# Sums of squares for the norm: seven of eight tiles added up on GpSimd, two products with ones on TensorE in place of eight

## The edit

A new function `sum_pool` lets GpSimd add the squares of tiles 1 to 6 to those of tile 0, in place, one after the other. `sum_pe` multiplies that sum and the squares of tile 7 by ones, two products where there were eight, both behind the last run of the stage. The seven norms behind an MLP or an output projection are changed, the one of the setup is not. A function without a caller (`wo_wide_pe`) is dropped.

```diff
+        def sum_pool(pool, squares):
+
+            for k in range(1, KT - 1):
+                pool.wait_ge(sem("sq_ready"), base("sq_ready") + k + 1)
+                if k > 1:
+                    pool.wait_ge(sem("sq_added"), base("sq_added") + k - 1)
+                nc.gpsimd.tensor_tensor(squares[:, 0], squares[:, 0], squares[:, k], ALU.add).then_inc(sem("sq_added"), 1)
+
+        def sum_pe(pe, squares):
+
+            pe.wait_ge(sem("sq_added"), base("sq_added") + KT - 2)
+            nc.tensor.matmul(bank(7, TOK), K["ones"], squares[:, 0], start=True, stop=False)
+            pe.wait_ge(sem("sq_ready"), base("sq_ready") + KT)
+            nc.tensor.matmul(bank(7, TOK), K["ones"], squares[:, KT - 1], start=False, stop=True).then_inc(sem("sum_done"), 1)
+
+        def sum_counts():
+            stat_counts()
+            add(sq_added=KT - 2)
...
@@ MLP, TensorE
                                     mm.then_inc(run_done, 1)
-                                    if stats and r > SLOTS:
-                                        stat_pe(pe, 2 * (r - SLOTS) + j - 2, hT)
...
                             if more:
                                 ada_turn(pe, L, i, mod_rows)
                             if stats:
-                                for k in (KT - 2, KT - 1):
-                                    stat_pe(pe, k, hT)
+                                sum_pe(pe, hT)
@@ MLP, GpSimd, behind its loop
+                        if more:
+                            sum_pool(pool, hT)
@@ wo_pe (layer 1)
                     mm.then_inc(run_done, 1)
-                    if g >= 2:
-                        stat_pe(pe, g - 2, squares)
-            for k in (KT - 2, KT - 1):
-                stat_pe(pe, k, squares)
+            sum_pe(pe, squares)
@@ differential attention (layers 0 and 3)
                     for g in range(4, KT):
                         pe_wo(pe, g, whole)
-                        stat_pe(pe, g - 4, hT)
-                    for kk in range(4, KT):
-                        stat_pe(pe, kk, hT)
+                    sum_pe(pe, hT)
+
+                @block.gpsimd
+                def _(pool):
+                    sum_pool(pool, hT)
@@ windowed attention (layer 2)
                     for g in range(3, KT):
                         pe_wo(pe, g, whole)
-                        if g >= 4:
-                            stat_pe(pe, g - 4, hT)
-                    for kk in range(4, KT):
-                        stat_pe(pe, kk, hT)
+                    sum_pe(pe, hT)
+
+                @block.gpsimd
+                def _(pool):
+                    sum_pool(pool, hT)
@@ output projection of RWKV (layer 1)
+                @block.gpsimd
+                def _(pool):
+                    sum_pool(pool, r_all)
```

More of the change, by code:

```diff
@@ L821, in mlp @@
             if more:
-                stat_counts()
+                sum_counts()
             add(acc_taken=FT, up_taken=FT, hid_ready=FT, split_ready=UNITS * QUARTERS, h_split=KT)
```

## The program it belongs to

```python
def rms_norm(x, gain=None):
    y = x * lax.rsqrt(jnp.mean(x * x, axis=-1, keepdims=True) + NORM_EPS)

def adaln(x, shift, scale):
    return rms_norm(x) * (1 + scale) + shift

def squared_relu_mlp(h, w1, w2):
    return jnp.square(jax.nn.relu(h @ w1)) @ w2
```

## The kernel as it stood

| | |
|---|---|
| time, median of 3 runs | 2657.51 us (2656.6 to 2657.99) |
| span of the profiled execution | 2652.4 us |
| TensorE matmul busy | 2457.7 us, 93% |
| TensorE weight load busy | 1973.0 us, 74% |
| VectorE busy | 1105.3 us, 42% |
| ScalarE busy | 906.0 us, 34% |
| GpSimd busy | 281.2 us, 11% |
| mean granted TensorE clock | 0.977 |

### Its profile

One profiled execution on the slowest core, in us unless ns is written; L12 is line 12 of the kernel. 1 busy time (PEld: TensorE's weight loads), 2 busy tenths in 40 slices (PEclk: granted clock), 3 DMA queues, 4 the chain that ended last, 5 costly groups with the idle time before them and its releaser, 6 DMA issues. The chain is left out here.

```text
span 2652.4 us, 51702 instructions
## 1 busy us (share of the span) xinstructions
PE 2457.7 (93%) x21864; PEld 1973.0 (74%) x21864; DVE 1105.3 (42%) x2031; ACT 906.0 (34%) x1683; POOL 281.2 (11%) x275
## 2 busy tenths in 40 slices
PE   4999899998998888888999999989999999989999
PEld 2566579997576777776799985459999765559998
DVE  2243243333414567652433334534333334434444
ACT  1344243323213344441432323534333244433332
POOL 0000011100013334330110000001111000001111
PEclk7999999999999999999999999999999999999999
DMA  8533266664121000001666641126666212134331
GB/s 271 183 112 127 80 207 190 193 201 140 64 95 38 9 13 9 8 10 35 191 196 199 193 145 48 52 64 209 213 194 193 96 64 80 56 99 132 127 127 56
DMA packets 310245, 312.74 MB, mean 118 GB/s; under 512 B 14306, under 2 KB 308012, under 8 KB 309932
## 3 DMA queue, kind: packets, MB, share of 16 engines
q1 hardware_dynamic: 302784, 304.09, 35.9%
q10 hardware_dynamic: 7276, 5.95, 0.7%
HBM read 305.55 MB, written 4.46 MB: 117 GB/s over the span
## 5 line engine op out<-in xcount | busy, mean ns | idle before, releaser
L633 PE MATMUL psum<-parts 128*128 128x384 f32 x5376 | 958.4, 336 | 0.0
L633 PEld LDWEIGHTS psum<-parts 128*128 128x128 f32 x5376 | 929.2, 188 | 32.0 <-DVE xT L438 11.1
L700 ACT ACTIVATE parts<-slab 128x2048 fp32r<-128x2048 f32 x128 | 244.7, 1911 | 368.5 <-PE psum L633 368.5
L760 DVE TENSOR_TENSOR parts<-slab,parts 128x2048 fp32r<-128x2048 f32 x128 | 293.4, 2292 | 179.9 <-ACT parts L700 179.7
L752 POOL TENSOR_TENSOR parts<-room_mlp,parts 128x384 fp32r<-128x384 f32 x128 | 129.7, 1014 | 1895.2 <-DVE room_mlp L770 1895.2
L438 DVE SCALAR_TENSOR_TENSOR xT<-psum,mod,xT 128x128 f32<-128x128 f32 x320 | 118.0, 412 | 407.7 <-PE psum L633 280.8
L972 PE MATMUL psum<-hT,slab 128*128 128x384 f32 x512 | 184.9, 505 | 10.3 <-DVE hT L420 8.8
L770 DVE TENSOR_TENSOR room_mlp<-hT 128x384 f32<-128x384 f32 x128 | 74.4, 581 | 243.8 <-ACT hT L705 243.8
L705 ACT ACTIVATE hT<-psum 128x384 f32<-128x384 f32 x128 | 62.9, 491 | 325.4 <-PE psum L633 240.6
L972 PEld LDWEIGHTS psum<-hT,slab 128*128 128x128 f32 x512 | 94.1, 193 | 81.4 <-issue 23.4
L638 PE MATMUL psum<-parts 128*128 128x384 f32 x512 | 107.5, 368 | 25.8 <-DVE parts L760 23.5
(11 more groups left out here) (278 smaller groups left out, 3233.1 us busy)
## 6 DMA issues: line engine op xcount, KB each, us to landing
slab<-in_mlp_w SPq DMA_DIRECT2D x128, 1024.0 KB, 5.3
ada_slab<-in_ada_w SPq DMA_DIRECT2D x96, 1024.0 KB, 7.6
slab<-in_da_wqkv SPq DMA_DIRECT2D x24, 1024.0 KB, 5.5
slab<-in_rwkv_wrkv SPq DMA_DIRECT2D x12, 1024.0 KB, 5.3
slab<-in_da_wo SPq DMA_DIRECT2D x8, 1024.0 KB, 5.2
slab<-in_swa_wqkv SPq DMA_DIRECT2D x6, 1024.0 KB, 5.1
slab<-in_rwkv_wo SPq DMA_DIRECT2D x4, 1024.0 KB, 5.8
slab<-in_swa_wo SPq DMA_DIRECT2D x4, 1024.0 KB, 5.4
```

Of the source, the lines that this page charges most:

```text
L633: mm = nc.tensor.matmul(out, x(a), y(b), start=first and n == 0, stop=last and n == 2)
L700: nc.scalar.activation(w[:, r % 2, 0], slab[:, g % SLOTS], ACT.Copy).then_inc(sem("hi_ready"), 1)
L760: nc.vector.tensor_tensor(w[:, r % 2, 1], slab[:, (start + r) % SLOTS], w[:, r % 2, 0].bitcast(F32), ALU.subtract).then_inc(split_ready, 1)
```

## Measured

Change in run time: -0.87%.

The change takes the kernel from 2657.06 us to 2632.82 us (medians of four runs each; 2631.05 to 2637.8 with the change). The ratio is 0.9913, with a 95% interval of 0.99 to 0.9926: 0.9% faster, clear of the noise, and inside the range that was forecast. The profiled execution's span went from 2652.4 to 2630.4 us.

The account below looks back on a forecast made before the run. The prediction took TensorE to set the pace where the change acts; 12.8 us and 8.5 us of removed product time made 21.3 us, taking 2657.5 us to 2636 us, with a range of 2630 to 2645 us.

Parts of the forecast that it names:

- The price of a product, 0.64 us: In the MLP's last quarter and output projections, each sum product between TensorE's runs costs its full 0.64 us.
- Which products count: Products ahead of the last run's end count: 12.8 us over four stages, 8.5 us over the projections of layers 0, 2, 3.
- 0.92 us of tail: Projections of layers 0, 2, 3: square 7 to Ln shrinks from 2.71 to 1.79 us, giving 0.92 us more each.
- That the additions lie off the path: In the seven changed norms, GpSimd's 1.04 us additions run while it is idle, so the two remaining products wait for nothing new.
- some 3 us: In the changed norms, the sixth addition follows square 6 and should be over some 3 us before square 7 exists.
- 4 to 5 us apart: In the changed stages, squares come 4 to 5 us apart, leaving room for GpSimd additions of 1.04 us.
- The way to slower: Six chained additions fall behind each norm's last square: 6.2 us per norm, 44 us over seven, about 2680 us; slower: chance 0.03.

## Afterwards

### Why the prediction was right

Forecast were 2636 us, 21.3 us less than before; measured were 2632.82 us, 24.2 us less.

**The main cause.** The gain is TensorE time: six products with ones fewer in each of seven norms, in stages where TensorE runs without a pause (from the first square to the last its rows leave no gap in any of the seven, before or after). The stretches of these stages, each from its first square to its Ln, are 21.59 us shorter in all. With all eight products kept and only moved behind the last run of the stage, the kernel took 2654.93 us, a ratio of 0.9999 to the kernel before; with six of them left out and nothing added on GpSimd (six tiles are then missing from the sum) it took 2634.03 us, the same as the change's 2632.82 us within the noise. With the change in the four output projections alone it took 2645.91 us; in its trace the projections kept their gain, and the MLPs were back within 0.3 us of their old lengths. So it is the number of products that counts, not that they interrupted other runs.

**The price of a product, 0.64 us, was right.** It was read as half the difference between a slab (the 48 matmul instructions of one load of MLP weights) with two products, 10.81 us, and one without, 9.53 us. The five products that left the stream of an MLP gave 3.17 to 3.33 us per norm, where 5 x 0.64 = 3.2 had been forecast. The matmul rows show 0.486 us for each of a product's two halves, which would have made it 0.97 us; the halves overlap, and the distance between starts is the price. The forecast by that distance came to 21.3 us; the seven stretches from the first square to the Ln gave 21.59 us.

**Which products count was right.** Forecast was that products behind the last run's end save little, because the tail (residual, last square, its product) is there anyway: 4 stages with five products in the stream, and 3 projections with three in the stream plus 0.92 us of tail. The projections of layers 0, 2 and 3 gave 2.85, 2.85 and 2.86 us against 2.84 forecast, and the tail from the last square to the Ln fell from 2.71 to 1.79 us. Counting all six products in all seven norms would have said 42 x 0.64 = 26.9 us, 5 us more than the stretches gave; the timed 24.2 us lie between the two counts, so it is the stretches that tell them apart.

**That the additions lie off the path was right.** The page after the change has them in one row, the hT tiles of six norms (the seventh norm's six are another row):

```profile
L393 POOL TENSOR_TENSOR hT<-hT 128x384 f32<-128x384 f32 x36 | 46.2, 1285 | 841.7 <-ACT hT L376 840.9
```

The timeline of the change at the end of layer 1's output projection shows the last of them against the last square:

```profile
1260.52 0.99 POOL L393 TENSOR_TENSOR room<-room 128x384 f32<-128x384 f32 x1 [4.17 <-ACT room L376]
...
1264.10 0.81 PE L398 MATMUL psum<-room,const 128*128 128x384 f32 x2
...
1265.08 0.52 ACT L376 ACTIVATE room<-xT 128x384 f32<-128x384 f32 x1 [4.64 <-DVE xT L457]
```

The sixth addition ends at 1261.51 us, 3.57 us before the last square begins; the forecast had said some 3 us. The sum's product then runs in the time in which TensorE waits for that square. In the MLPs the room is 2.5 us (639.61 to 642.15 us in layer 0):

```profile
638.59 1.02 POOL L393 TENSOR_TENSOR hT<-hT 128x384 f32<-128x384 f32 x1 [4.36 <-ACT hT L376]
...
642.15 0.52 ACT L376 ACTIVATE hT<-xT 128x384 f32<-128x384 f32 x1 [3.36 <-DVE xT L457]
```

Not all squares come 4 to 5 us apart, as the forecast had it: in the projections of layers 0, 2 and 3 the first three or four come together, and there the chained additions follow one another about 1.14 us apart. The later squares, 5.16 us apart, leave them the time. That this room is what makes them free was tried by taking it away: with the six additions begun only after the last square, the kernel took 2691.88 us, 1.4% slower than before.

**The way to slower was named but sized too low.** Additions behind the last square were put at 6.2 us per norm and a time of 2680 us. With the additions begun only after the last square, 8.4 us were measured in six of the norms and 2691.88 us in all. The terms left out are the sum's own product, which then also stands behind the additions (0.65 us), and the clock: while TensorE waited for GpSimd its granted clock fell to 0.50 (its level of 1.2 GHz), and the stretch from the first product behind the wait to the Ln took 3.24 us, against 1.85 us at the full clock. That these 1.4 us are the clock's is read from the rows and not tried alone.

**What stays within the noise.** Outside the seven stretches single stages moved both ways between the two profiled executions: the RWKV mixer was 2.6 us longer after the change, the attention of layer 3 was 3.2 us shorter, though neither was touched. The windows of the last eighth of that attention, 30 us of the kernel before and then of the one after, differ in the granted clock (the number before the DMA share):

```profile
2310.50:2340.71 30.21, 26.28 (x99) 15.65 (x98) 7.00 (x17) 8.98 (x23) 0.00 (x0) 0.94 0.00 0
```

```profile
2290.69:2320.49 29.80, 25.86 (x103) 15.64 (x102) 7.39 (x19) 8.99 (x24) 0.00 (x0) 1.00 0.00 1
```

The eighth ahead of it has 0.94 and 1.00 too. An estimate from these: 0.06 of 60 us is 3.6 us, about the 3.2 us. Across the six profiled kernels the untouched stretch from layer 0's last Ln to the first square of layer 1's projection took 576.6 to 584.1 us. The interval of the measured ratio is 19.7 to 26.6 us of gain; the 21.6 us of the stretches lie in it, and the 2.6 us between them and the timed 24.2 us are not put down to anything.

### What to carry to other kernels

On a stage where one engine runs without a pause, price an operation by how much farther apart its neighbours start, not by its row's duration. Count those that stand ahead of the stage's last piece of work in full, and those behind it only for what they add to the tail (0.92 us for three products here). Work moved to an idle engine was free here, where its last piece ended before the next input that the path waits for. Check that gap, not the engine's busy share: it was 2.5 to 3.6 us, and without it the same work cost 8.4 us in six of seven norms.

### What the runs showed of the hardware that was not expected

Six of the 42 additions on GpSimd, the first and the third in each MLP, took 2.70 us in place of 0.99 to 1.02 us. The timeline of the change in layer 0's MLP shows why:

```profile
614.81 2.29 DVE L778 TENSOR_TENSOR parts<-slab,parts 128x2048 fp32r<-128x2048 f32 x1 [1.27 <-ACT parts L716]
615.27 2.70 POOL L393 TENSOR_TENSOR hT<-hT 128x384 f32<-128x384 f32 x1 [9.76 <-ACT hT L376]
...
619.54 1.02 POOL L393 TENSOR_TENSOR hT<-hT 128x384 f32<-128x384 f32 x1 [1.57 <-ACT hT L376]
```

The long one began while VectorE was in a subtraction of two tensors in SBUF, and ended 0.87 us after that was over; the next one found VectorE idle. All six began 0.46 us into such a subtraction, and no other addition overlapped one; three others overlapped VectorE's addition of the residual, which reads PSUM, and took 0.99 to 1.00 us. VectorE's subtraction kept its 2.29 us (mean 2292 ns over 128 of them, before and after). The Trainium skill says of this, on the page "SBUF — State Buffer" in the section "SBUF: two separate sides", that VectorE with two SBUF inputs and GpSimd share a pair of ports, that whichever starts first holds it for its whole instruction, and that the other one blocks. The trace agrees: 2.70 us is about the rest of VectorE's instruction (1.83 us, from 615.27 to 617.10) and most of an undisturbed addition (0.87 us). In all six VectorE had started first.

TensorE's granted clock falls around every one of the seven norms, before the change as after it: in the 10 us that begin at the Ln it is 0.50 to 0.83 on average. The windows behind layer 3's projection, before and after:

```profile
2367.93:2377.93 10.00, 3.85 (x9) 2.47 (x10) 8.66 (x16) 9.86 (x19) 0.00 (x0) 0.73 0.43 144
```

```profile
2344.85:2354.85 10.00, 3.86 (x9) 2.48 (x10) 8.67 (x16) 9.86 (x19) 0.00 (x0) 0.66 0.55 177
```

TensorE is busy for 3.9 of these 10 us, since the next stage's first products wait for ScalarE and VectorE, which normalise the tiles and split the weights, and for part of the time it runs at 1.2 GHz. From this Ln to the end the kernel took 284.47 us before and 285.55 us after the change, and between 284.6 and 285.7 us in the four experiments; so the 1.1 us are not put down to the change.
